# Time mixing: the order of GpSimd's list, with the unit matrices ahead of y's output and the shifted addition issued behind the keys

### Which function is being tuned?

```python
def rwkv7_mix(p, shift_prev, s0, mu, ...):
    prev = jnp.concatenate([shift_prev[:, None, :], p[:, :-1]], axis=1)
    ps = p + (prev - p) * mu                      # the shifted addition
    r, k, v, wl, al = jnp.split(ps, ...)
    ...
    kk = kk * lax.rsqrt(jnp.maximum(jnp.sum(jnp.square(kk), -1, keepdims=True), 1e-24))
    k = k * (1.0 + (a - 1.0) * k_a)
    # wkv7_scan, one position after the other:
    #   sa = S @ -kk;  S = S * decay + sa (kk * a)^T + v k^T;  y = S @ r
    y = (y - mean) * lax.rsqrt(var + GN_EPS)
    y = y * gn_g + gn_b
    y = y + jnp.sum(r * k * r_k, -1, keepdims=True) * v
```

### What was edited?

Only the order of GpSimd's list in the loop of the steps changes. The issue of the shifted addition goes from the head of the step to behind `keys` and `finish_a`, and the two `eye` go ahead of `finish`.

```diff
             for t in range(STEPS):
-                if has(t + 3):
-                    shift(t + 3)
                 if has(t + 1):
                     keys(t + 1)
                 if has(t - 2):
                     finish_a(t - 2)
-                if has(t - 2):
-                    finish(t - 2)
+                if has(t + 3):
+                    shift(t + 3)
                 if has(t + 1):
                     eye(t + 1, 0)
                     eye(t + 1, 1)
+                if has(t - 2):
+                    finish(t - 2)
                 if has(t + 2):
                     norm_k(t + 2)
```

### Where does the old version spend its time?

The page is one execution under the profiler, slowest core; times in us unless marked ns, Lnnn a source line. Parts: engine busy times, 40 slices in busy tenths (PEclk is TensorE's granted clock), DMA queues, the critical chain, the costliest instruction groups (busy, mean ns, idle before and its releaser), DMA issues. The chain is left out here.

```text
span 2011.9 us, 44100 instructions; the slowest of 8 cores (1993.1 to 2011.9 us)
## 1 busy us (share of the span) xinstructions
PE 1707.6 (85%) x19219; PEld 1483.5 (74%) x19219; DVE 865.8 (43%) x1781; ACT 390.4 (19%) x959; POOL 731.6 (36%) x430
## 2 busy tenths in 40 slices
PE   6699999999999977888887888389979999968345
PEld 6699999999999965776766777368857777746221
DVE  3210122222233327887887878586570000035133
ACT  2200000000021113433433443221120000025110
POOL 3022201221132125555555545478534566300111
PEclk9899999999999988999999999689979999979677
DMA  6622244443331263133265320157223333255412
GB/s 163 142 73 84 60 139 141 147 135 131 117 103 55 55 138 67 36 69 75 51 152 145 67 48 13 44 161 252 66 85 111 126 125 128 98 146 163 165 49 80
DMA packets 126960, 211.51 MB, mean 105 GB/s; under 512 B 16485, under 2 KB 78024, under 8 KB 126402
## 3 DMA queue, kind: packets, MB, share of 16 engines
q1 hardware_dynamic: 110018, 147.37, 24.4%
q0 software_dynamic: 16064, 50.41, 10.1%
q10 hardware_dynamic: 688, 10.93, 1.9%
HBM read 145.41 MB, written 75.81 MB: 110 GB/s over the span
## 5 line engine op out<-in xcount | busy, mean ns | idle before, releaser
L212 PE MATMUL ei_ps<-ei_w_high,x_high 128*128 128x340 f32 (+6 forms) x1144 | 360.0, 315 | 38.8 <-DVE x_low L263 23.1
L212 PE MATMUL ei_ps<-ei_w_low,x_high 128*128 128x340 f32 (+6 forms) x1144 | 359.4, 314 | 0.0
L212 PE MATMUL ei_ps<-ei_w_high,x_low 128*128 128x340 f32 (+6 forms) x1144 | 359.3, 314 | 0.0
L212 PEld LDWEIGHTS ei_ps<-ei_w_high,x_high 128*128 128x128 f32 (+1 forms) x1144 | 213.4, 187 | 41.2 <-DVE x_low L263 35.9
L190 POOL TENSOR_TENSOR ei_w_high<-ei_w,ei_one 128x2720 fp32r<-128x2720 f32 (+4 forms) x12 | 53.9, 4491 | 497.1 <-PE ei_ps L212 487.8
L212 PEld LDWEIGHTS ei_ps<-ei_w_low,x_high 128*128 128x128 f32 (+1 forms) x1144 | 213.3, 186 | 1.1
L212 PEld LDWEIGHTS ei_ps<-ei_w_high,x_low 128*128 128x128 f32 (+1 forms) x1144 | 213.2, 186 | 1.1
L423 PE MATMUL oi_ps<-oi_w_high,x_high 128*128 128x512 f32 (+1 forms) x352 | 144.0, 409 | 12.7 <-POOL oi_w_low L394 6.3
L423 PE MATMUL oi_ps<-oi_w_low,x_high 128*128 128x512 f32 (+1 forms) x352 | 141.7, 402 | 0.0
L423 PE MATMUL oi_ps<-oi_w_high,x_low 128*128 128x512 f32 (+1 forms) x352 | 141.6, 402 | 0.0
L286 DVE TENSOR_TENSOR ei_stage<-ei_ps,ei_mu 128x336 f32<-128x336 f32 (+5 forms) x85 | 42.8, 504 | 223.0 <-PE ei_ps L212 220.2
(11 more groups left out here) (296 smaller groups left out, 3581.4 us busy)
## 6 DMA issues: line engine op xcount, KB each, us to landing
oi_w<-in_odd_w_in POOLq DMA_DIRECT2D x8, 2048.0 KB, 8.9
em_rkv<-s_p SPq DMA_DIRECT2D x32, 384.0 KB, 5.5
em_rkv<-s_p_before POOLq DMA_DIRECT2D x32, 384.0 KB, 6.3
s_p<-oi_stage SPq DMA_DIRECT2D x42, 256.0 KB
s_p<-ei_stage SPq DMA_DIRECT2D x60, 168.0 KB
s_p_before<-ei_stage SPq DMA_DIRECT2D x60, 168.0 KB
ei_x_in<-in_xT SPq DMA_DIRECT2D x15, 512.0 KB, 7.1
out_kv_sample<-in_cache ACTq DMA_DIRECT2D x15, 512.0 KB, 4.4
```

The source lines that it names most:

```text
L212: mm = nc.tensor.matmul(ps[n % NB][0:rows, 0:cw], x[:, k, :], w[:, k, :], start=(k == 0 and i == 0), stop=(k == KD - 1 and i == 2))
```

### What were the times without the change?

| | us |
|---|---|
| time, median of three runs | 2015.63 |
| the profiled execution's own time | 2013.94 |
| its span, slowest of 8 cores (core 3) | 2011.9 |
| spans of all cores | 1993.1 to 2011.9 |
| PE busy in it | 1707.6 (85%) |
| VectorE busy | 865.8 (43%) |
| ScalarE busy | 390.4 (19%) |
| GpSimd busy | 731.6 (36%) |
| stretch 768 to 1262 (the time mixing): PE / VectorE / ScalarE / GpSimd busy | 421.6 / 392.2 / 192.1 / 257.2 |
| one step, from `keys` to `keys` on GpSimd (928.12 to 958.83) | 30.7 |
| start of the shifted addition's issue in this step | 950.70 |
| issue of a shifted addition to its landing, median | 6.3 |

### What was predicted before the run?

It took the time mixing as 17 steps of about 30.7 us with no engine always busy. A 10.5 us gain less some 5 us left 5 to 10; 2015.6 less about 8 gave 2007.6 us, range 1997 to 2018.

### Did it help?

Run time went up by 0.81%.

The changed kernel takes 2030.05 us (median of four runs) against 2015.94 us for the kernel before beside it. The ratio is 1.0081 with a 95% interval of 1.0061 to 1.0100: slower by 0.8%, where a gain of 0.4% was forecast. Medians here and in the experiments may contain disturbed executions, which the ratios leave out, so the ratio is the figure to compare. The profiled execution spans 2028.3 us on its slowest core; all later rows of the changed kernel are of that core, core 7.

The account below looks back on a forecast made before the run.

Parts of the forecast that it names:

- the cost of y's output beside VectorE: Start of the inversion: y's output slows VectorE's small tensor_scalar of ss, 0.36 us a step, some 5 us in all.
- 10.5 us of wait: Start of the inversion: VectorE no longer waits for GpSimd's unit matrices, 0.87 us in a step, 10.5 us in 12 steps.
- its later issue makes no new wait: Shifted addition issued some 16 us later in its step; sums wanted next step, about 10 us of slack expected.
- The strongest rival: Time mixing: slowed VectorE operations and late keys cost 1.5 us a step more than gained, 2035 us; no separate chance.

### Why was the prediction wrong?

**The main cause.** The change puts GpSimd's three instructions of y's output (tensor_tensor, 3.7 us together) beside two VectorE instructions, which are held until the GpSimd instruction under way is through. VectorE's product that takes the blocks of two out of the second masked matrix, both of whose inputs are in SBUF, went from 0.38 to 1.47 us, and its clamp of 8 columns (the maximum with 1e-24) from 0.17 to 1.19 us. With the output's work left out, and all else as changed, both durations fell back (0.43 and 0.17 us) and the ratio to the kernel before went from 1.0081 to 0.9910; with memsets of more than the same length in its place the product stayed at 0.43 us and the ratio at 0.9936. The Trainium skill, SBUF — State Buffer, section "Who interferes with whom", says that a VectorE instruction with two SBUF inputs contends with a GpSimd instruction that reads SBUF and not with one that only writes, and that the later one stands until the earlier one is through. These two runs agree: 1.47 us beside the tensor_tensor, 0.43 us beside the memset. Another pair of the same traces does not: a VectorE product of 128x512 with two SBUF inputs took 0.70 us beside GpSimd's power on 128x8, itself 1.64 us long. There the measurement decides, and it shows no block. The same section counts tensor_scalar among the VectorE instructions that can run in a two-port mode, in which they contend with GpSimd; the clamp agrees, at 1.19 us beside the tensor_tensor and 0.49 us beside the memset.

**The step that failed.** The prediction put the cost of y's output beside VectorE at 0.36 us a step, read from another small instruction (0.17 to 0.53 us) whose neighbour on GpSimd had only 0.5 us left. What such an instruction loses is the rest of the GpSimd instruction under way, here up to 1.26 us: the clamp lost 1.02 us. And it priced one instruction only. The second product, 0.38 us in the profile before because GpSimd was just then idle, stood at nothing in the sum and lost 1.09 us. That it could be blocked was to be seen before the change: there the first product took 0.94 us, ending 0.29 us after GpSimd's unit matrices were through. The sum was loose besides: its terms, 10.5 us of wait less 5 us of cost, give 5.5 us, and it took off 8.

**What was right.** The wait on the unit matrices did vanish, 0.87 us a step, and the first product got 0.52 us shorter besides. The sum of a step is then: 1.39 us gained, 2.11 us lost in the two instructions; a further 0.14 us of waiting for the second unit matrix and small changes in the gaps bring it to the 0.92 us that the timeline shows from the second mask to the next masks (4.18 against 5.10 us). The steps that keep the full clock show that this stretch is on the path, as their length moves with it: 29.5 us before, 30.4 us with the change, and 28.4 us without y's output, where the stretch is 3.02 us.

**What came on top.** From the first keys to the last the eight cores lost 19.9 us (481.7 to 501.6, medians), of which the span of the slowest core shows 16.4 (2011.9 to 2028.3). In the 13 steps between them the stretch from the second mask to the next masks adds up to 51.7 us before and 66.1 after on the median core, 14.4 us more. That is more than 13 times 0.92, since in 17 of the 104 such steps of the eight cores VectorE did not wait before and the stretch took about 3.02 us. For the other 5.5 us the clock is the likely source. With one long step of each core left out, 22 of 96 steps keep the full clock before and 3 of 96 after, and the others take 30.7 and 31.8 us in median. In a step of the changed kernel PE waited 2.36 us instead of 1.34 for VectorE, and behind it its granted clock fell to about half: PE's next two large products took 2.04 us together instead of 1.10. That the clock makes up the whole rest is inferred from these rows and was not isolated by a run. The Trainium skill, TensorE: Matmul & The Clock Gate, section "What's actually happening", describes a clock that activity keeps at 2.4 GHz and idleness lowers to 1.2 GHz; the trace agrees with the direction (0.52 granted behind the longer wait), but the kernel before also lost it in steps with the short wait, so one wait alone does not decide.

**The path.** The change with the clamp alone removed came out at 1.0011 of the kernel before (0.9994 to 1.0029): the clamp carried most of the loss, and what is left of the gain and of the product's delay nearly cancel.

**The shifted addition.** The prediction held that its later issue makes no new wait. That was right, and it was no part of the loss: alone it gave 0.9972 (0.9956 to 0.9989), and the unit matrices alone 1.0086 (1.0056 to 1.0116), all of the loss. The delay of the load was real: with the unit matrices ahead and the issue left at the head of the step, GpSimd waited 7.48 us there, where it waited 2.65 us before; the change avoids this by issuing later.

**The other side.** The strongest rival that the prediction named joined two things: several VectorE instructions slowed by y's output, and the next step's keys waiting for the later addition. It gave 2035 us; 2030.05 us was measured. Only the first of the two happened, so the rival had the main mechanism and half of its reasons. The mistake was in the sum: the size given to the one instruction, and nothing for the other.

### What carries over to other kernels?

Before a GpSimd instruction is moved, list the VectorE instructions that will stand beside it in its new place, and price each one that reads two SBUF tensors, and each tensor_scalar on SBUF, at up to the length of the GpSimd instruction, however small the VectorE instruction is. This is a bound: beside the power on 128x8 a product of 128x512 lost nothing. Such a block shows as a longer duration and not as a wait, so compare the shortest and longest duration of one shape and see whether the long ones end with a GpSimd instruction. VectorE's transposes and reductions, with one input, and its masks, with one of two inputs in PSUM, lost nothing beside y's output: they kept 0.45, 0.64 and 0.42 us.

### What was unexpected of the hardware?

- Not every GpSimd instruction that reads SBUF holds a product with two SBUF inputs. On core 7 of the changed kernel the product of the keys started 0.04 us behind GpSimd's power on 128x8 and took 0.70 us, as it did in 13 of 17 steps; beside GpSimd's tensor_tensor of 128x512 it takes up to 1.66 us:

```profile
931.37 1.64 POOL L785 TENSOR_TENSOR em_rstd<-em_var,em_half 128x8 f32<-128x8 f32 x1
931.41 0.70 DVE L842 TENSOR_TENSOR em_kk<-em_rkv,em_par 128x512 f32<-128x512 f32 x1
```

- The block works both ways: in the changed kernel the second unit matrix took 0.90 us on GpSimd instead of 0.72, since VectorE's first product had started first, and y's second instruction 1.22 instead of 1.04 us behind the second product.
- The clamp behaves differently beside two kinds of GpSimd instruction. Beside a tensor_tensor it takes 1.19 us and holds what follows; beside a memset its end is late (0.49 us, 0.03 us behind the end of the memset under way), but the next instruction starts 0.08 us behind its start, as it does with GpSimd idle.
- An instruction on 128x8 numbers, 0.17 us by itself, was worth 0.7% of a 2 ms kernel in the wrong place.
- Moving the issue of the shifted addition into GpSimd's idle time gave 0.3%: VectorE then waited for the unit matrices 70 times instead of 95 on the eight cores. Why it did stays open.
